# Matmuls on constants in front of four waits of TensorE, in a two-layer encoder trunk

## The edit

Four groups of matmuls are added in each layer, with 11, 19, 15 and 9 in them. Each multiplies the identity by the constant block `mats` (128 x 384, float32) into a PSUM bank that nobody reads afterwards. In front of the second group stands a wait on the evacuation of the last output tile.

```diff
+            def idle_matmuls(n, b):
+
+                for _ in range(n):
+                    MM(bank(b, 0, 3 * P), ident, mats.rearrange("p a b -> p (a b)"), start=True, stop=True)
+
...
+                idle_matmuls(11, 0)
                 turn_y(0)
                 pe.wait_ge(dv_wl, KC)
...
                 route(T - 1)
 
 
+                pe.wait_ge(dv_x1, T)
+                idle_matmuls(19, 0)
                 pe.wait_ge(dv_r, 2)
                 MM(bank(7, 0, T * E), tri, r_M.rearrange("p t e -> p (t e)"), start=True, stop=False)
                 MM(bank(7, 0, T * E), ones, r_pre[:, 0:T, :].rearrange("p t e -> p (t e)"), start=False, stop=True)
                 MM(bank(7, T * E, T * E + E), ones, r_pre[:, T, :], start=True, stop=True).then_inc(pe_r, 1)
 
+                idle_matmuls(15, 0)
                 pe.wait_ge(dv_slot, 1)
                 for k in range(2 * T):
                     ins = MM(bank(6, 0, NBLK), hot_row[:, k, :], hot_blk[:, k, :], start=(k == 0), stop=(k == 2 * T - 1))
...
+                idle_matmuls(9, 2)
                 turn_rows(0, 0)
                 turn_rows(0, 1)
                 up(0, 0)
```

## The program it belongs to

```
for l in range(DEPTH):                                   # DEPTH = 2
    hn = rms_norm(x, norm1_g[l]); proj = hn @ w_in[l]
    y_lru, y_diff, y_mla = (RG-LRU, differential attention, latent attention of the columns of proj)
    x = x + concat([y_lru, y_diff, y_mla]) @ w_out[l]
    x = x + hierarchical_moe(rms_norm(x, norm2_g[l]))
# hierarchical_moe: logits of 4 groups and 32 experts, the best group, two experts in it;
# the 2048 (token, expert) pairs are sorted by expert into blocks of 128 rows;
# each block: (silu(xb @ w1[e]) * (xb @ w3[e])) @ w2[e], weighted and added back to its tokens
```

## The kernel as it stood

| | us |
|---|---|
| median of three runs | 2195.41 (2192.31 to 2201.18) |
| profiled execution: its time, its span | 2192.47, 2190.6 |
| TensorE matmuls busy (share of the span) | 1949.3 (89%) |
| VectorE, ScalarE, GpSimd busy | 1258.2, 1008.2, 440.9 |
| share of the chain that ended last: TensorE, VectorE, DMA | 75%, 10%, 6% |
| router logits of one tile (L1807 x16), at 625.77 us and at 689.52 us, the last | 1.71, 3.64 |
| transposes of one tile (L1795 x8), at 620.76 us and at 687.11 us, the last | 0.87, 1.64 |
| first 48 up-projection matmuls of the experts (L1878), in layer 0 | 12.12 |
| 24 of them later in the stage | 5.47 |

### Profiler output for the unedited kernel

How to read it: one execution, slowest core, us unless ns; L and a number is a source line. 1 busy time by engine, 2 the same in 40 slices (tenths; PEclk the granted TensorE clock), 3 DMA queues, 4 the chain that set the end, 5 groups by cost and what they waited for, 6 DMA issues and landing times.

```text
span 2190.6 us, 27327 instructions
## 1 busy us (share of the span) xinstructions
PE 1949.3 (89%) x9166; PEld 1397.2 (64%) x9166; DVE 1258.2 (57%) x2301; ACT 1008.2 (46%) x1918; POOL 440.9 (20%) x386
## 2 busy tenths in 40 slices
PE   6999989999796699999479999899997948999992
PEld 3455647888685576776245455588886846676761
DVE  3144377888544666666432453678884356666663
ACT  2023257888311366666120232578881114666660
POOL 1143140000100143321012421400001002343320
PEclk9999998999897799999789999999998977999996
DMA  7020121122134699998640202112121356999978
GB/s 270 29 87 27 65 58 30 30 59 91 55 111 185 245 354 360 366 365 317 248 168 29 87 27 84 39 30 54 35 107 58 116 217 228 356 364 369 362 276 319
DMA packets 118270, 365.69 MB, mean 167 GB/s; under 512 B 19106, under 2 KB 27916, under 8 KB 118156
## 3 DMA queue, kind: packets, MB, share of 16 engines
q1 hardware_dynamic: 98572, 326.45, 41.8%
q0 software_dynamic: 18432, 33.60, 4.1%
q10 hardware_dynamic: 1152, 4.19, 0.5%
HBM read 322.23 MB, written 75.50 MB: 182 GB/s over the span
## 4 chain that ended last, share of the span: by engine, by line
PE 75%; DVE 10%; DMA 6%; issue 3%; ACT 2%; POOL 2%; SPq 1%; POOLq 0%; another core or an unknown queue 0%; ACTq 0%; DVEq 0%
PE PS L1878 14%; PE PS L1595 13%; PE PS L1830 8%; PE PS L1899 8%; PE PS L1755 7%; PE PS L1729 6%; PE PS L1622 5%; PE PS L1742 4%; DMA mem<-in_exp_w 3%; PE PS L1863 2%; POOL mem L590 1%; PE PS L1807 1%; DVE mem L1246 1%; DMA mem<-y_rows 1%; PE PS L1687 1%
## 5 line engine op out<-in xcount | busy, mean ns | idle before, releaser
L1470 DVE TENSOR_TENSOR w_up_low<-mem,w_up_high 128x2048 fp32r<-128x2048 f32 x128 | 287.6, 2289 | 215.2 <-ACT w_up_high L919 215.1
L1595 PE MATMUL PS<-mem 128*128 128x384 f32 (+1 forms) x1024 | 331.0, 479 | 0.0
L588 POOL TENSOR_SCALAR mem<-mem 128x1 f32<-128x1 f32 (+4 forms) x126 | 51.1, 405 | 1117.4 <-DVE mem L1281 446.1
L1595 PEld LDWEIGHTS PS<-mem 128*128 128x128 f32 x1024 | 191.4, 190 | 120.3 <-issue 2.9
L831 ACT ACTIVATE mem<-mem 128x1024 f32<-128x1024 f32 (+7 forms) x288 | 221.1, 770 | 81.3 <-DVE mem L1246 81.2
L1246 DVE CUSTOM_DVE_ANT_0 mem<-PS,mem 128x1024 f32<-128x1024 f32 (+7 forms) x288 | 210.6, 755 | 67.4 <-PE PS L1729 64.7
L919 ACT ACTIVATE w_up_high<-mem 128x2048 fp32r<-128x2048 f32 x128 | 237.7, 1907 | 18.2 <-DMA mem<-in_exp_w 18.2
L1899 PE MATMUL PS<-mem 128*128 128x512 f32 x512 | 232.0, 596 | 2.6 <-ACT mem L938 2.6
L1755 PEld LDWEIGHTS PS<-mem 128*128 128x128 f32 x1728 | 216.8, 192 | 21.8 <-issue 10.6
L1878 PE MATMUL PS<-w_up_high,rows_high 128*128 128x512 f32 x512 | 222.1, 434 | 1.8 <-DVE rows_low L1478 1.7
L1755 PE MATMUL PS<-mem 128*128 128x64 f32 x1728 | 215.4, 270 | 0.0
(11 more groups left out here) (262 smaller groups left out, 3020.9 us busy)
## 6 DMA issues: line engine op xcount, KB each, us to landing
mem<-in_exp_w SPq DMA_DIRECT2D x192, 1024.0 KB, 15.1
mem<-y_rows SPq DMA_DIRECT2D x32, 512.0 KB, 7.2
mem<-in_w_in SPq DMA_DIRECT2D x6, 1536.0 KB, 7.5
k_stack<-qk_parts SPq DMA_DIRECT2D x36, 256.0 KB, 4.2
q_stack<-qk_parts SPq DMA_DIRECT2D x36, 256.0 KB, 6.4
out<-mem SPq DMA_DIRECT2D x2, 4096.0 KB, 20.1
mem<-in_w_out SPq DMA_DIRECT2D x16, 512.0 KB, 7.6
mem<-out SPq DMA_DIRECT2D x16, 512.0 KB, 4.1
```

What stands on the lines that cost most here:

```text
L1470: V.tensor_tensor(w_up_lo[b % 4][c].bitcast(F32R), w_up[b % 4][c], w_up_hi[b % 2][c], ALU.subtract).then_inc(m_wl, 1)
L1595: ins = MM(bank(b, 0, n), xnT[:, k, tile(i)], w_in_sb[g % 2][:, k, 0:n], start=(k == 0), stop=(k == KC - 1))
```

## On the chip

About level: a run takes 0.41% less time than it did.

The changed kernel takes 2186.89 us (median of 20 runs, 2180.62 to 2200.87), the kernel before 2195.20 us in its 20 runs (2190.22 to 2201.18). The ratio is 0.9959, with a 95% interval from 0.9945 to 0.9974: 0.41% faster, which is 9.0 us (5.7 to 12.1). The profiled execution of the changed kernel took 2186.59 us.

The account below looks back on a forecast made before the run. The path waits on VectorE, GpSimd or the gather, then on TensorE at its low clock. Gains near 9.5 us a layer, less 0.3, 1 and 1, leave about 7, 14 for two: 2181 us, range 2173 to 2192.

Parts of the forecast that it names:

- Projection behind the first wait: Output projection and the transposes before it: high clock gains 2.0 us and 0.5 us a layer, less 1 us.
- a second gap: Gap of 2.65 us following the first group: the clock may fall again there, 1 us taken off.
- Second group: Three count matmuls gain about 1.2 us; the 19 added matmuls start at low clock, end after 14.3 us, cost about 0.3 us.
- Slot matmuls, behind the third wait: Slot matmuls at the high clock gain 3.5 us a layer, half of their 7.06 us.
- Row transposes and first up-projection: Behind the wait for the gather of rows: high clock gains about 1 us in transposes, 1.5 us in up-projection.
- a gather that meets the weight loads: Gather of rows, issued earlier, meets the tail of the weight loads: 1 us taken off.
- the gain reaches the end: Expert stage behind the added groups is a chain of TensorE's own, so the gain should reach the end.
- The other side that was named: Clock stays low during added matmuls, which overrun the waits: near 2250 us; chance of a slower kernel given as 0.06.

Follow-up runs that it names:

- the kernel with the first group and its bridge: The changed kernel without its last three groups, with four matmuls added between first transposes and projection: 2189.28 us, ratio 0.9989 to the kernel before.

## Afterwards

### Why the prediction was right in direction and too high in amount

The forecast was 2181 us, 14 us of gain, with a range of 2173 to 2192 us; the kernel took 2186.89 us, 9.0 us less by the ratio. The time lies in the range, but the gain is 0.41%, and a gain of over 0.5% had been held the likeliest, at 0.67. The main cause of the gain is what was forecast: matmuls on constants that last until the wait ends leave TensorE at 2.4 GHz for the work behind it. Two numbers show it. With the third and fourth group cut from 15 and 9 matmuls to 8 and 3, so that they stop 5.7 and 3.8 us ahead of the work, the slot matmuls are back at 7.07 us and the first 48 up-projection matmuls at 12.36 us, and the time at that of the kernel before (ratio 0.9993, 0.9975 to 1.0012). With the whole change it is 0.9959 (0.9945 to 0.9974), and with all groups but the first 0.9940 (0.9921 to 0.9960).

Term by term, per layer (layer 0, layer 1), from the traces before and after. The forecast's terms, as they were listed, come to 7.4 us a layer, which it rounded to 7.

- **Projection behind the first wait: forecast 1.5 us (2.5 us less 1 us for a second gap); measured a loss of 0.24 and a gain of 0.76.** This step failed. The added matmuls held the clock through the first transposes (0.88 instead of 1.54 us), but then TensorE waits another 2.85 us for VectorE. In layer 0 the granted clock was 0.50 again when the projection began; in layer 1 the projection began at 1.00 and the clock fell about 1 us into it. The forecast had seen that gap and taken off 1 us for it; it takes most of the 2.5 us. The group alone gives a ratio of 1.0007 (0.9989 to 1.0024). In the traces something is left of it: with the group, and that gap open, the stretch from the end of attention to the end of the first 72 projection matmuls takes 31.2 to 32.0 us (eight layers of four kernels, mean 31.5), without the group 31.8 to 32.7 us (six layers of three kernels, mean 32.3). That is some 0.8 us a layer, too little for the times to resolve. With four more matmuls in that second gap the first 24 projection matmuls took 5.71 us, where the whole change took 8.20 and 7.35 us.
- **Second group: forecast 0.9 us (1.2 us in the count matmuls, less 0.3 us of overrun); measured 0.07 and 0.29 us**, from the last router logits to the slot matmuls (27.27 and 27.25 us before, 27.20 and 26.96 after). The count matmuls, behind the wait for the choice of experts, did fall, the first two instructions from 1.22 to 0.59 us. But the group started at the low clock and took 15.23 and 14.99 us, not 14.3, and its overrun, 1.3 and 1.0 us instead of 0.3, ate the gain: at full clock 19 matmuls are 12.3 us, so the low clock at the start cost 3.0 and 2.7 us, where 2 us had been allowed.
- **Slot matmuls, behind the third wait: forecast 3.5 us, measured 2.16 and 1.93 us.** The forecast halved their time, as if the clock stayed up. The third group ended 1.2 us ahead of the wait, and the clock fell while the slot matmuls ran. With two more matmuls in the group they took 3.71 us.
- **Row transposes and first up-projection: forecast 2.5 us, less 1 us for a gather that meets the weight loads; measured 2.12 and 2.53 us.** The deduction was wrong, and no run shows such a loss: the slowest of the first four gathers took 5.5 and 5.9 us from issue to landing, against 5.6 and 5.7 us before. The fourth group started at the low clock, took 8.07 us instead of 5.8 in layer 0, and so lasted until the gather had landed. That slowness helped, and it was luck, as the forecast had sized the group at full clock: in the kernel with the third and fourth group alone it ran at the high clock, ended early, and the up-projection fell back to 12.44 us.

The terms add up to 4.1 and 5.5 us, 9.6 us in the two layers, against 9.0 us by the ratio. The step that the gain reaches the end held: from the end of the first 48 up-projection matmuls to the large input projection of the next layer it takes 367.3 us before and 367.6 us after, and in layer 1 to the end of the program 350.4 and 350.2 us. That 9.6 comes so near to 9.0 is in part luck: the spans of the two executions traced differ by 5.9 us only, mostly because attention, ahead of the added matmuls, took longer in that of the changed kernel (it ended 1.2 us later in layer 0, and took 2.1 us longer in layer 1). The other side that was named, a clock that stays low during all added matmuls and a time near 2250 us, did not come: in each group that had found the clock low it rose, and the second group took 15.23 us, not the 24.5 us of 19 matmuls at twice 0.645 us.

What stays open is the remainder between traces and times in single kernels. Taken from one trace each, the stretch behind attention (to the end of the first 72 projection matmuls) and the stretch behind the last router logits (to the end of the first 48 up-projection matmuls) are together 5.1 us shorter with the third and fourth group alone, and 8.5 us with all groups but the first; the times are 11.0 us (7.2 to 14.7) and 13.2 us (8.8 to 17.3) less.

### What to carry to other kernels

Where TensorE waits on the critical path at its low clock, price what follows at both clocks from rows of the same profile, and count a keep-busy group only where it lasts until the wait ends: one that stops early can be worth nothing (7.07 us either way for the slot matmuls here), and one that runs over is paid in full. Look for the next gap behind the first instructions after the wait as well, since a group in front of the wait does not carry across it. When an early group is lengthened or the clock is kept up, size the later groups again, because they too become faster and end sooner.

### What the runs showed of the hardware that was not expected

The granted clock can fall while TensorE has work without a break: in the changed kernel it went from 1.00 to 0.50 at about 724 us, in a stretch with 2.40 of 2.40 us busy, behind an idle time of 1.21 us that had itself passed at 1.00. With that idle time closed by two more matmuls, the same instructions ran at 1.00 throughout. In layer 1 it fell in the same way within the first projection matmuls, which had begun at 1.00 behind an idle time of 2.85 us.

How many matmuls run slowly behind such a gap changes from one passage to the next: the first 24 of the projection took 7.29 to 8.52 us in the traces that had an idle time of 2.6 to 2.9 us in front of it, and in the kernel before nine of them were slow in layer 0 and eleven in layer 1 (about 0.6 us each instead of 0.4). The Trainium skill, in TensorE: Matmul & The Clock Gate, Part 1: The HAM clock gate, says that one kernel shows different numbers of slow matmuls at its start from run to run. These traces show the same behind a gap in the middle of a kernel.

Some of the spread between executions lies where nothing was changed. Attention of layer 0, ahead of every added matmul, ended between 558.27 us (the kernel before) and 567.61 us (the kernel with the first group and its bridge) in the eight traces; in the latter its last 18 value matmuls took 3.94 us, and before 2.34 us. In layer 1 of the changed kernel the same 18 took 3.94 us, at a granted clock of 0.50 in a stretch in which TensorE was busy for 4.00 of 4.00 us. A difference of 9 us, as large as the gain, needs many runs of both kernels.
